# A two-layer encoder on one core: the first expert round's gate/up in two halves around its gather, finer buffer release, eight blank products

## The diff under test

In round 0, part 0 of the gather is taken to SBUF at once, and `gate_up` runs chunks 0 to 3 before TensorE turns the pick matrix and gathers part 1 and the next round's part 0; chunks 4 to 7 follow. A new semaphore `freed_half` is counted after chunk 0 of round 0, and the 1 MB transfer of unit 10 waits for it, in place of the whole of unit 0. The two 512 KB transfers of unit 10 are issued ahead of unit 8. Unit 45 comes in two transfers of 1 MB. In the last round, scatter products of round 6 take the place of gather products inside `gate_up`, and the order of down and scatter blocks changes. The blank products go from 14 to 8. The last output transfer is issued by ScalarE, and the other three in another order.

```diff
@@ -83,7 +83,8 @@
 SPLIT = NBUF
-NBLANK = 14
+EXTRA_AT = 8
+NBLANK = 8
 
@@ -342,7 +343,7 @@
         "head_landed", "const_landed", "fin_landed", "x0_landed", "x1_landed", "cleared", "blank",
-        "landed_up", "landed_wo", "landed_extra", "freed", "freed_attn",
+        "landed_up", "landed_wo", "landed_extra", "landed_k6", "freed", "freed_half", "freed_attn",
         "sq_act", "sq_dve", "rms0_ready", "rms1_ready", "passed", "hT_ps", "hT_sb", "mixedT_sb",
@@ -380,6 +381,8 @@
             return halves[e][:, c * 512:(c + 1) * 512]
+        if n == SPLIT:
+            return ring[:, BUF[n] * UNIT + (e - 2) * 1024 + c * 512:BUF[n] * UNIT + (e - 2) * 1024 + (c + 1) * 512]
         return unit_down(n)[:, e, c, :]
@@ -397,6 +400,10 @@
         eng.sem_inc(s["passed"], 1)
+
+    def gathered(l, done, i):
+
+        return 2 * NIT * done + l + 2 * i
 
@@ -530,20 +537,28 @@
                     held = held_by(n)
-                    if n == SPLIT:
+                    if n == EXTRA_AT:
                         if not first:
...
                         for e in range(2):
-                            sp.dma_start(halves[e], w_units[l * NIT + n // 6, n % 6, :, 1024 * e:1024 * (e + 1)]).then_inc(s["landed_extra"], 16)
+                            sp.dma_start(halves[e], w_units[l * NIT + SPLIT // 6, SPLIT % 6, :, 1024 * e:1024 * (e + 1)]).then_inc(s["landed_extra"], 16)
+                    if n == SPLIT:
+                        sp.wait_ge(s["freed_half"], before + 1)
+                        past(sp)
+                        sp.dma_start(ring[:, BUF[n] * UNIT:BUF[n] * UNIT + 2048], w_units[l * NIT + n // 6, n % 6, :, 2048:]).then_inc(
+                            landed[BUF[n]], 16)
+                        continue
                     if held is None and first:
...
                         past(sp)
-                    if n == SPLIT:
-                        sp.dma_start(ring[:, BUF[n] * UNIT + 2048:(BUF[n] + 1) * UNIT], w_units[l * NIT + n // 6, n % 6, :, 2048:]).then_inc(
-                            landed[BUF[n]], 16)
+                    if n == NUNIT - 3:
+                        for k in range(2):
+                            sp.dma_start(ring[:, BUF[n] * UNIT + 2048 * k:BUF[n] * UNIT + 2048 * (k + 1)],
+                                         w_units[l * NIT + n // 6, n % 6, :, 2048 * k:2048 * (k + 1)]).then_inc(
+                                landed[BUF[n]] if k else s["landed_k6"], 16)
                     elif n < NUNIT - 2:
@@ -581,11 +596,10 @@
                         sp.reg_add(passes, passes, 1)
-            for tt in range(TT):
-                for half in range(2):
-                    sp.wait_ge(s["out_act" if half else "out_dve"], tt + 1)
-                    sp.dma_start(out_d[:, tt, half * 512:(half + 1) * 512],
-                                 hTf[:, tt * D + half * 512:tt * D + (half + 1) * 512]).then_inc(s["out_landed"], 16)
+            for tt, half in ((0, 1), (0, 0), (1, 0)):
+                sp.wait_ge(s["out_act" if half else "out_dve"], tt + 1)
+                sp.dma_start(out_d[:, tt, half * 512:(half + 1) * 512],
+                             hTf[:, tt * D + half * 512:tt * D + (half + 1) * 512]).then_inc(s["out_landed"], 16)
             sp.wait_ge(s["out_landed"], 32 * TT)
@@ -610,19 +624,18 @@
 
-            def gather(q, n, part, a=0, b=4):
+            def gather(q, n, part):
 
...
                 pe.wait_ge(s["pick_ready"], q + 1)
-                for k in range(k0 + a, k0 + b):
+                for k in range(k0, k0 + 4):
                     for tt in range(TT):
...
                             first = mm
-                if b == 4:
-                    mm.then_inc(s["gath_ps"], 1)
-                return first if part and a == 0 else None
+                mm.then_inc(s["gath_ps"], 1)
+                return first if part else None
 
@@ -868,7 +881,6 @@
                 gather(before * NIT + l, 0, 0)
-                gather(before * NIT + l, 0, 1)
                 npass = load_npass(pe, l)
@@ -877,14 +889,21 @@
 
-                    def gate_up(i):
+                    def gate_up(i, u, q):
 
...
                             n = 6 * i + k // 2
+                            if i == 0 and k == KD // 2:
+                                pe.wait_ge(s["weighed"], l + 1)
+                                turn_pick(l, q, 0)
+                                gather(q, 0, 1)
+                                gather(q + 1, 1, 0)
+                                pe.wait_ge(s["gath_sb"], gathered(l, done, 0) + 2)
                             if i == NIT - 1 and k in (KD - 4, KD - 2):
-                                a = k + 4 - KD
-                                gather(done * NIT + l + i + 1, i + 1, 1, a, a + 2)
-                            if k % 2 == 0:
+                                scatter_tile(u - 1, i - 1, 1, (k - (KD - 4)) // 2)
+                            if n == NUNIT - 3 and k % 2 == 0:
+                                pe.wait_ge(s["landed_k6"], 16 * done + 16)
+                            elif k % 2 == 0 or n == NUNIT - 3:
                                 unit_in(n)
@@ -893,6 +912,8 @@
                                     mm.then_inc(s["gu_ps"], 1)
+                            if i == k == 0:
+                                mm.then_inc(s["freed_half"], 1)
                             if k in (1, 3, 5):
@@ -948,29 +969,29 @@
 
+                    def scatter_tile(u, i, half, tt):
+
+                        pe.wait_ge(s["y_dve" if half == 0 else "y_act"], u + 1 if half == 0 else done * (NIT - 1) + i + 1)
+                        mm = pe.matmul(ps[:, 2 * tt + half, :], pickT[i % 2][:, tt * P:(tt + 1) * P], y_sb[:, half, :],
+                                       start=False, stop=False, skip_group_check=True)
+                        if tt == 0 and half == 0:
+                            mm.then_inc(s["freed"], 1)
+                        if tt == 1:
+                            mm.then_inc(s["acc0_ready" if half == 0 else "acc1_ready"], 1)
+
                     def scatter(u, i, half):
 
-                        pe.wait_ge(s["y_dve" if half == 0 else "y_act"], u + 1 if half == 0 else done * (NIT - 1) + i + 1)
                         for tt in range(TT):
-                            mm = pe.matmul(ps[:, 2 * tt + half, :], pickT[i % 2][:, tt * P:(tt + 1) * P], y_sb[:, half, :],
-                                           start=False, stop=False, skip_group_check=True)
-                            if tt == 0 and half == 0:
-                                mm.then_inc(s["freed"], 1)
-                        mm.then_inc(s["acc0_ready" if half == 0 else "acc1_ready"], 1)
+                            scatter_tile(u, i, half, tt)
 
...
                         q = done * NIT + l + i
-                        if i == 0:
-                            pe.wait_ge(s["weighed"], l + 1)
-                            turn_pick(l, q, 0)
-                        pe.wait_ge(s["gath_sb"], 2 * q + 2)
+                        pe.wait_ge(s["gath_sb"], gathered(l, done, i) + (1 if i == 0 else 2))
                         if wide(l, i):
...
                             pe.wait_ge(s["comb_sb"], u + 1)
-                        gate_up(i)
-                        if i == 0:
-                            gather(q + 1, 1, 0)
+                        gate_up(i, u, q)
                         if i < NIT - 1:
@@ -983,15 +1004,18 @@
 
-                        pe.wait_ge(s["gath_sb"], 2 * q + 4)
+                        pe.wait_ge(s["gath_sb"], gathered(l, done, i + 1) + (1 if i == NIT - 1 else 2))
                         if i == NIT - 1:
...
                             pe.wait_ge(s["pickT_sb"], u + 1)
-                            for m in range(2, 5):
-                                scatter_block(u, m - 2)
-                                down_block(m)
+                            scatter_block(u, 0)
+                            scatter_block(u, 1)
+                            down_block(2)
+                            down_block(3)
+                            scatter_block(u, 2)
+                            down_block(4)
                             scatter_block(u, 3)
@@ -1006,7 +1030,10 @@
                         turn_pick(l, q + 1, i + 1)
-                        scatter(u, i, 1)
+                        if i < NIT - 2:
+                            scatter(u, i, 1)
+                        else:
+                            pe.wait_ge(s["y_act"], done * (NIT - 1) + i + 1)
                         gather(q + 2, i + 2, 0)
@@ -1165,6 +1192,8 @@
                 act.activation(hTf[:, tt * D + 512:tt * D + D], x[:, tt, 512:D], ACT.Copy, scale=rs[:, tt:tt + 1]).then_inc(s["out_act"], 1)
+            act.wait_ge(s["out_act"], TT)
+            act.dma_start(out_d[:, 1, 512:D], hTf[:, D + 512:2 * D]).then_inc(s["out_landed"], 16)
 
@@ -1536,10 +1565,10 @@
 
-                def gather_out(q, n, part):
+                def gather_out(events, n, part):
 
                     bank, k0 = ((5, 0), (4, 4))[part]
```

(16 more changed lines are left out.)

## The program it belongs to

```python
def hier_moe(h, w_rg, b_rg, w_re, b_re, w_gate, w_up, w_down):   # D 1024, expert width 256
    t = h.reshape(B * S, D)                                      # 256 tokens
    ...                                                          # best group, then its top 2 of 8 experts
    comb = (jax.nn.one_hot(g_idx, N_GROUPS)[:, :, None] * comb_e[:, None, :]).astype(t.dtype)
    y = jnp.zeros_like(t)
    for g in range(N_GROUPS):
        a = jnp.einsum('td,edf->tef', t, w_gate[g])
        u = jnp.einsum('td,edf->tef', t, w_up[g])
        hid = jax.nn.silu(a) * u * comb[:, g, :, None]
        y = y + jnp.einsum('tef,efd->td', hid, w_down[g])
    return y.reshape(B, S, D)

for l in range(DEPTH):                                           # DEPTH 2
    x = x + attention(rms_norm(x, attn_norm[l]))                 # in, three mixers, out
    x = x + hier_moe(rms_norm(x, ffn_norm[l]), ...)
return rms_norm(x, final_norm)
```

## Where the time went without the edit

| | us |
|---|---|
| median of 3 runs | 702.04 (700.91 to 702.19) |
| profiled execution, own time | 701.36 |
| its span in the profile | 699.6 |
| TensorE matmul busy | 626.5 (90%) |
| expert weights' share of the chain that ended last | 29% |
| same chain, TensorE | 65% |

### One profiled run, no edit

How to read it: one execution, slowest core, us unless ns; L and a number is a source line. 1 busy time by engine, 2 the same in 40 slices (tenths; PEclk the granted TensorE clock), 3 DMA queues, 4 the chain that set the end, 5 groups by cost and what they waited for, 6 DMA issues and landing times.

```text
span 699.6 us, 9732 instructions
## 1 busy us (share of the span) xinstructions
PE 626.5 (90%) x3762; PEld 337.2 (48%) x3762; DVE 191.1 (27%) x617; ACT 135.3 (19%) x381; POOL 39.3 (6%) x103
## 2 busy tenths in 40 slices
PE   8999999999999777767799999999999999957775
PEld 6566655564444322423455666556544444423233
DVE  2032686251111110100130527833421111110103
ACT  1022565122001000100101236722200100100002
POOL 1041000110000000000000401010000000000001
PEclk9999999999999999989999999999999999999999
DMA  8930049799999999999996000879899999999994
GB/s 366 430 158 1 0 160 430 320 344 365 426 429 426 429 426 427 429 426 427 417 426 288 1 0 1 351 315 411 328 427 430 425 429 424 429 429 424 430 420 188
DMA packets 19775, 234.60 MB, mean 335 GB/s; under 512 B 2192, under 2 KB 2320, under 8 KB 4240
## 3 DMA queue, kind: packets, MB, share of 16 engines
q1 hardware_dynamic: 19584, 233.90, 80.1%
q10 hardware_dynamic: 144, 0.07, 0.0%
HBM read 232.92 MB, written 1.05 MB: 334 GB/s over the span
## 4 chain that ended last, share of the span: by engine, by line
PE 65%; DMA 29%; DVE 2%; ACT 2%; issue 1%; SPq 0%; DVEq 0%; POOLq 0%; POOL 0%; ACTq 0%
DMA ring<-expert_units_dram 29%; PE banks L654 16%; PE banks L891 9%; PE banks L735 8%; PE banks L619 6%; PE banks L955 5%; PE banks L905 4%; PE banks L752 3%; PE banks L783 2%; PE banks L686 2%; PE banks L693 1%; PE banks L813 1%; PE banks L820 1%; PE banks L848 1%; PE banks L598 1%
## 5 line engine op out<-in xcount | busy, mean ns | idle before, releaser
L891 PE MATMUL banks<-ring,shared 128*32 128x512 f32 (+1 forms) x1024 | 132.4, 630 | 33.8 <-DMA ring<-expert_units_dram 33.3
L654 PE MATMUL banks<-ring 128*128 128x384 f32 (+2 forms) x320 | 115.3, 514 | 0.9 <-DVE ring L1286 0.9
L891 PEld LDWEIGHTS banks<-ring,shared 128*32 128x32 f32 (+1 forms) x1024 | 33.1, 115 | 115.9 <-issue 62.8
L654 PEld LDWEIGHTS banks<-ring 128*128 128x128 f32 x320 | 59.8, 190 | 45.4 <-issue 24.6
L905 PE MATMUL banks<-ring,shared 128*32 128x512 f32 (+1 forms) x432 | 54.1, 596 | 20.2 <-DMA ring<-expert_units_dram 14.0
L1585 DVE SCALAR_TENSOR_TENSOR shared<-shared,cc,banks 128x256 f32<-128x256 f32 x17 | 8.2, 481 | 150.2 <-ACT shared L1135 150.2
L1135 ACT ACTIVATE shared<-banks,slot_rs 128x256 f32<-128x256 f32 x17 | 8.0, 473 | 195.2 <-PE banks L891 195.2
L619 PEld LDWEIGHTS banks<-shared,x 128*128 128x128 f32 x320 | 38.4, 194 | 14.8 <-issue 13.0
L1543 DVE TENSOR_TENSOR shared<-banks,cst 128x512 f32<-128x512 f32 x36 | 24.9, 691 | 71.6 <-PE banks L619 71.1
L735 PE MATMUL banks<-ring,shared 128*128 128x512 f32 x96 | 43.8, 596 | 0.0
L619 PE MATMUL banks<-shared,x 128*128 128x128 f32 x320 | 40.7, 281 | 0.1
(11 more groups left out here) (200 smaller groups left out, 638.9 us busy)
## 6 DMA issues: line engine op xcount, KB each, us to landing
ring<-expert_units_dram SPq DMA_DIRECT2D x90, 2048.0 KB, 25.4
ring<-in_w_in_dram SPq DMA_DIRECT2D x16, 1040.0 KB, 23.2
ring<-in_w_out_dram SPq DMA_DIRECT2D x4, 2048.0 KB, 31.4
ring<-expert_units_dram SPq DMA_DIRECT2D x8, 1024.0 KB, 42.5
ring<-in_w_up_dram SPq DMA_DIRECT2D x2, 1632.0 KB, 27.8
ring<-expert_units_dram SPq DMA_DIRECT2D x4, 512.0 KB, 36.6
cst<-const_dram SPq DMA_DIRECT2D x1, 1144.5 KB, 23.9
x<-in_x_dram SPq DMA_DIRECT2D x2, 512.0 KB, 5.3
```

What stands on the lines that cost most here:

```text
L654: mm = pe.matmul(ps[:, bank, 0:w], hT[:, k, tt * P:(tt + 1) * P], win[:, k, c0:c0 + w], start=(k == 0), stop=(k == KD - 1))
L891: mm = pe.matmul(ps[r0:r0 + w, gu_bank(l, i, j // 2), :].rearrange("p (w f) -> p w f", w=2), hTg[i % 2][:, k, r0:r0 + w], unit_gu(n)[:, k ...
```

## Measured

The edit saved 0.68% of the run time.

Timed in turn with the kernel before, the changed kernel took 698.26 us (median of 8 runs, 695.80 to 699.19) against 702.77 us (8 runs, 700.91 to 704.74): a ratio of 0.9932, with a 95% interval of 0.9917 to 0.9947, or 4.5 us by the medians. The profiled execution is the slowest of the eight, 699.19 us with a span of 697.4, so the two traces differ by only 2.2 us. How the trace's 2.2 us go with the 4.5 us of the medians is part of the story.

What follows compares the result with a forecast made beforehand. The weight stream was taken to bound each layer from round 0 to its end, TensorE the attention ahead of it. Terms 1.7 + 1.3 + 1.1 + 0.6 = 4.7 us gave 697.3 us, range 695.0 to 700.0.

Steps and rivals of the forecast that it cites:

- The main cause: Weight stream at each layer's round 0: less transfer lost while unit 10 waits, net 1.7 us first layer, 1.3 second.
- The load of unit 10's 1 MB: Round 0: with half the gather ahead of gate/up and chunk 0 done sooner, this load goes about 3 us sooner.
- A new hole ahead of unit 12: Round 0: chunk 5 ends some 2.8 us later, unit 12 waits for it, the stream runs dry about 1.5 us.
- The down half of round 0 later at no cost: Round 0: the down half comes 1.7 us later, behind the stream, at no cost.
- What fills the stream: Start of each mixture: unit 10's load goes sooner through the split; loads moved ahead of unit 8 also fill holes, unpriced.
- The program's start: Fewer blanks at the start: they end near 4.6 instead of 7.16; 1.1 of 2.5 us counted, since first weights must land.
- The danger named with it: Program start: shorter blanks leave TensorE at the lower clock through the first products, 1.5 us more; part of the slower case, 0.05.
- The tail and the output: End of layers and program: the tail's order and the output's second queue give an estimated 0.6 us together.
- only the bytes missed at the mixture's start count: From round 0 to layer's end the stream is the bound; only bytes it fails to move at its start count.
- The strongest way to slower: Hole before unit 12 outgrows the closed one by 1 us a layer, plus slow first products: 704 us; chance of slower 0.05.

Runs made afterwards that it cites:

- all of the start undone: Changed kernel with whole gather before gate/up, 512 KB transfers after unit 9, unit 10 awaiting all of unit 0, VectorE weighing experts before gather copies: 699.93 us.
- the three undone kernels: Changed kernel with round 0's split, early transfers and early release undone: with a wait between gather parts 703.44 us, without it 701.60, also VectorE's old order 699.93.

## Looking back

### Why the prediction was right, and in which steps it was not

The forecast was 697.3 us from 702.0, a gain of 4.7; 4.5 was measured (698.26 against 702.77 us, ratio 0.9932).

The main cause is the one forecast: the weight stream, which ends both layers, loses less around the start of each mixture. From a layer's first gather to the end of the wait for its next to last gate/up unit (unit 44) the traces show 181.22 and 180.73 us before, 179.53 and 179.17 after: 1.7 and 1.6 us, where 1.7 and 1.3 were forecast. Runs show it too. In three pairs of kernels that differ only in the early transfers and the early release of unit 10, with the whole gather first, taking both away cost 2.5, 2.9 and 2.0 us, each clear of zero (the last pair 698.27 against 699.93 us, ratios 0.9927 and 0.9955).

That the sum came within 0.2 us is in part luck, since several of its terms failed or were mis-sized:

- The load of unit 10's 1 MB was to go about 3 us sooner. It went 2.65 us sooner after the gather's start (4.10 against 6.75). But the hole ahead of unit 10, 1.9 us before, which this was to close, is still 1.8 us in the first layer: this step failed. From the gather on, in the 28 us behind its start, the stream lost 3.5 and 3.3 us before and 3.8 and 2.4 after.
- A new hole ahead of unit 12, since the turned matrix and the gather stand before chunk 4: 1.5 us forecast, 1.4 seen. Right. The down half of round 0 later at no cost, 1.7 us: 1.9 later (18.26 against 16.33 us after the gather's start); no loss of the stream behind it shows. Right.
- What fills the stream: the forecast took its gain from the earlier release by way of the split, and named the transfers moved ahead of unit 8 as an extra without a price. They are the larger part: in the 24 us ahead of the gather, while the stream waits for attention's buffers, it lost 3.6 and 2.3 us before and 1.2 and 0.9 after. Alone they are worth little: on the kernel before they gave 0.8 us (701.23 us, ratio 0.9988, interval 0.9976 to 1.0001), since the stream then ran dry for 4.5 us until unit 0 was released. With them alone put back late, the split and the early release kept, the kernel took 698.76 us (0.9958), by the ratios 1.8 us more than the changed kernel, give or take 1.7, and as much as with all of the start undone (0.9955). So they gave more with the early release than without, 1.8 us against 0.8, and the intervals of the two overlap; the windows of the stream show why. The early release without both the early transfers and the split was not run.
- The split of gate/up, half of the change's code, shows nothing in the time: with it alone undone the kernel took 698.27 us (0.9927), the same within 1.8 us. Its traces differ by 0.5 and 1.3 us in the stages from gather to unit 44, so a gain of up to that size is neither shown nor excluded.
- The program's start, 1.1 us: the traces show 1.30 (first gather at 149.73 against 151.03), held by the first weights as forecast. But with 14 blank products again the gather came at 149.78, since the same 28 array products took 4.78 us instead of 6.04. The term is 0 to 1.3 us, by when TensorE speeds up; its share in the median stays open (698.14 us with 14, ratio 0.9945, interval 0.9926 to 0.9963). The danger named with it, real products at the lower clock behind fewer blanks, came about and cost nothing: the eight products behind the blanks took 1.97 us in place of 1.04, and TensorE still waited for weights until 7.21.
- The tail and the output, 0.6 us together: mis-sized. The output gave 0.12. The tail's new order takes 17.26 us at the full clock against 17.82 and 18.03, so 0.6 to 0.8 less a layer. But it runs two scatter blocks together right behind the second down block, and at 1.2 GHz when the clock has fallen in the waits before: 18.37 and 20.26 us in the profiled execution. Of the 18 tails in the nine traces that have this order, five took 17.26 or 17.27 us and thirteen 17.80 to 20.26. The old order was seen four times: 17.82, 17.82, 18.03, 18.99. So it does not hold that only the bytes missed at the mixture's start count: in the profiled pair the tails gave 2.78 us back.
- 0.31 us came from the second layer's attention, in no term. In the kernel before, VectorE has an idle gap of 0.29 us, of no visible cause, in the routing of the second token tile, on the path to the gather; in the changed kernel the gap (0.43 us) falls in the first tile's, which has slack.

What stays open: no run undoes the tail's order, unit 45's two loads or the output by itself. The timed runs give the rest of the change (blanks, tail, output) 3.2 us, give or take 1.2 (start undone with VectorE's order as before, 699.93 us), its stages about 1.7 and its mean tail less than nothing. The two measures of the stream also disagree for the kernel with the early transfers put back late: 2.6 us less lost than before by the windows, 0.2 by the mark at unit 44. A likely reason why the time shows less than the stream gains, argued and not isolated by a run: when the weights come sooner, more of the slow stretch falls on the tail, so part of the gain is given back there.

The strongest way to slower, the second hole outgrowing the first together with a slow first stretch, did not come about: in the first layer the holes at units 10 and 12 after, 1.8 and 1.4 us, are together 1.3 us more than the one of 1.9 before, but the wait for attention ahead of the gather lost 2.4 us less.

### What to carry to other kernels

When a stream has several holes in a row, closing one alone moves it to the next: price early loads and early releases together (here the early loads alone only moved 1.6 us of loss in each layer to behind the gather's start), and follow each buffer's release to the load that waits for it. Cut the traces at common marks and compare stages; a sum that comes out right can hide one term that fails and another that makes up for it. Undoing a reordering is an experiment only if the undone kernel reaches the same instruction distances as the old one; here it took three forms to get within 0.3 us. Where that is hard, compare two kernels with the same flaw: the three pairs above gave 2.0 to 2.9 us, where the three undone kernels against the changed one gave 1.6 to 5.8.

### What the runs showed of the hardware

The first products run at about half speed for a time that differs between executions. In three kernels that begin with the same 28 array products of 128 columns these took 6.04 us (the kernel before), 5.70 (it with the early transfers) and 4.78 (the changed kernel with 14 blanks), all from 1.12 on. In the last, the profile counts 7 and 6 products in the microseconds from 2 and 3, and 11 and 12 in those from 4 and 5. The eight products right behind the 28 took 1.04 us in all three, 130 ns each, where the 28 took 216 each on the average in the first. The PEclk column reads 1.00 all along there, so the clock at the program's start is read from the durations. The Trainium skill, "TensorE: Matmul & The Clock Gate", Part 1, states that the number of slow matmuls at a kernel's start varies from run to run of the same kernel. These traces, one for each kernel, agree as far as they go.

The clock also falls in the last rounds, where TensorE waits for weights between short bursts, and what matters is where the slow stretch lands. In all five tails of 17.26 or 17.27 us it was on unit 44's products (2.68 to 3.60 us for what takes 1.92 at 2.4 GHz), whose lateness the next wait takes up; on the scatters behind the last waits the tail is up to 20.26. One tail had both, 3.45 us on unit 44 and slow scatters, and took 18.87. The same page, "HAM oscillation — how this bites in real kernels", tells of a kernel whose compute for each tile is shorter than the wait for the next transfer, so that the next tile starts at the low clock. The changed kernel's last tail agrees: a granted clock of 0.50 from 680 to 686 us, behind windows of 0.53 and 1.07 us busy in 2. Timed executions of the changed kernel spread from 695.80 to 699.19 us, those before from 700.91 to 704.74.
